# First modulation of a two-layer transformer block in two stages, with half a projection between them

### What does this kernel compute?

```python
c_act = jax.nn.silu(c)
mod = (c_act @ w_mod[l] + b_mod[l])[:, None, :]
sh1, sc1, g1, sh2, sc2, g2 = jnp.split(mod, N_MOD, axis=-1)
h = rms_norm(x) * (1 + sc1) + sh1
proj = h @ w_in          # its first 512 columns are "qkv" product c=0
```

### Which lines change?

The four chunks are made in the order (0,0), (1,0), (0,1), (1,1), so that after two of them shift and scale for k = 0 to 3 are known. `("vt",)` moves ahead of the third chunk. The first half of product c=0 (piece 0, k = 0 to 3, 24 matmuls) is made on TensorE between the second and the third chunk; the second half stays at its old place, behind the fourth. `mod_ready` is counted up twice, once a stage: ScalarE and VectorE apply j = 0 and 1 after the first, j = 2 and 3 after the second. In the list of transfers piece 0 goes ahead of the third chunk's halves, and piece 1 comes behind the fourth's. No instruction of arithmetic is taken out: one addition group fewer in one place, one `+ 1.0` more (two of 128x4 for one of 128x8).

```diff
--- before.py
+++ after.py
@@ -232,7 +232,7 @@
     return fill_at(s) is not None and fill_at(s)[1] == fill_at(s)[2] - 1
 
 
-FIRST_MODS = [(v, c) for v in (0, 1) for c in range(2)]
+FIRST_MODS = [(v, c) for c in range(2) for v in (0, 1)]
 
 
 def later_mods(l):
@@ -254,10 +254,11 @@
         self.add(("c",), "act")
         self.first_modulation(*FIRST_MODS[0])
         self.transposes("tr1", 0)
-        for v, c in FIRST_MODS[1:3]:
+        self.first_modulation(*FIRST_MODS[1])
+        self.add(("vt",), "acc")
+        self.add(("qkv_first", 0, 0), "acc")
+        for v, c in FIRST_MODS[2:]:
             self.first_modulation(v, c)
-        self.add(("vt",), "acc")
-        self.first_modulation(*FIRST_MODS[3])
         for l in range(L):
             if l:
                 self.transposes("tr1", l)
@@ -362,7 +363,8 @@
 
     def product(self, name, l, c):
 
-        self.add((name + "_first", l, c), "acc")
+        if (name, l, c) != ("qkv", 0, 0):
+            self.add((name + "_first", l, c), "acc")
         for j in range(2):
             self.add(("qkv", l, c, j) if name == "qkv" else (name, l, 2 * c + j),
                      "dve" if name in ("ya", "yl") else "act")
@@ -456,11 +458,16 @@
         self.items, self.last_read = [], []
         for l in range(L):
             if l == 0:
-                for v, c in FIRST_MODS:
+                for i, (v, c) in enumerate(FIRST_MODS):
+                    if i == 2:
+                        self.add(("qkv", 0, 0, 0), mix_done_key(0, MIX_AT["qkv", 0]))
                     for half in range(2):
                         self.add(("mod", 0, v, c, half), ("mr", 0, v, c))
             for c in range(3):
-                self.mix("qkv", l, c)
+                if l == c == 0:
+                    self.add(("qkv", 0, 0, 1), mix_done_key(0, MIX_AT["qkv", 0] + 1))
+                else:
+                    self.mix("qkv", l, c)
                 self.mod(l, c)
             for c in range(2):
                 self.mix("xr", l, c)
@@ -1327,9 +1334,9 @@
                     if half == 0:
                         done(mm)
 
-            def mix_nat(l, c, act):
-
-                for half in range(2):
+            def mix_nat(l, c, act, halves=(0, 1)):
+
+                for half in halves:
                     w = mix_weights(l, MIX_AT["qkv", c] + half)
                     for t in range(TT):
                         b = bank(("qkv", l, c, t)) if half else open_bank(("qkv", l, c, t))
@@ -1571,11 +1578,12 @@
             first_modulation(0)
             turn("tr1", 0, xn, "xn_ready", 0)
             first_modulation(1)
-            first_modulation(2)
             pe.wait_ge(sem("rows_landed"), 16 * L * 14)
             for i, n in enumerate((V1N, V1N, BMN, BMN, V2N)):
                 mm = pe.transpose(ps[:, 0, 96 * i + 16:96 * i + 16 + n], rows[0:n, i, :], ident[0:n, 0:n])
             done(mm)
+            mix_nat(0, 0, (hT_hi, hT_lo), (0,))
+            first_modulation(2)
             first_modulation(3)
 
             for l in range(L):
@@ -1600,7 +1608,7 @@
                         done(mm)
 
                 for c in range(3):
-                    mix_nat(l, c, h_split)
+                    mix_nat(l, c, h_split, (1,) if l == c == 0 else (0, 1))
                     modulation(l, c)
                 for c in range(2):
                     mix_T("xr", l, c, h_split)
@@ -2211,9 +2219,11 @@
 
                 if l:
                     round_piece(0)
-                act.wait_ge(sem("mod_ready"), 2 * l + 1 if l == 0 else 3)
+                act.wait_ge(sem("mod_ready"), 1 if l == 0 else 4)
                 scale, shift = modc[:, l, KD:2 * KD], modc[:, l, 0:KD]
                 for j in (0, 2):
+                    if l == 0 and j == 2:
+                        act.wait_ge(sem("mod_ready"), 2)
                     b = full(act, ("tr1", l, j))
                     for i in range(2):
                         k = 2 * j + i
@@ -2905,13 +2915,12 @@
                 dve.wait_ge(pe_done, value["mr", 0, *FIRST_MODS[i]])
                 dve.tensor_copy(mod_row[:, i], ps[:, i, :]).then_inc(sem("first_rows_copied"), 1)
 
-            for i in range(3):
+            for i in range(2):
                 copy_first_rows(i)
             dve.wait_ge(pe_done, value["vt",])
             for i, dst in enumerate((vt1[:, 0], vt1[:, 1], bmT[:, 0], bmT[:, 1], vt2)):
                 ins = dve.tensor_copy(dst, ps[:, 0, 96 * i + 16:96 * i + 16 + dst.shape[-1]])
             link(ins)
-            copy_first_rows(3)
 
 
             neg = small[:, 0:32].rearrange("p (l n) -> p l n", l=L)
@@ -2925,21 +2934,25 @@
             def mod_ready(name, l, at):
 
                 src = bmT[:, l, 0:16] if at == 0 else bmT[:, l, 24:40]
-                if (name, l) == ("mA", 0):
-                    for i in range(4):
-                        dve.wait_ge(pe_done, value["mc", 0, *FIRST_MODS[i]])
-                        ins = tt(modc[:, l, 4 * i:4 * i + 4], ps[:, i, 0:4], src[:, 4 * i:4 * i + 4], ALU.add)
-                    link(ins)
-                else:
-                    wait_emptied(dve, ("mf", l, 1 if at == 0 else 4, 1))
-                    link(tt(modc[:, l, at:at + 16], modc[:, l, at:at + 16], src, ALU.add))
+                wait_emptied(dve, ("mf", l, 1 if at == 0 else 4, 1))
+                link(tt(modc[:, l, at:at + 16], modc[:, l, at:at + 16], src, ALU.add))
                 ts(modc[:, l, at + 8:at + 16], modc[:, l, at + 8:at + 16], 1.0, ALU.add)\
                     .then_inc(sem("mod_ready"), 1)
-                dve.wait_ge(sem("mod_ready"), {("mA", 0): 1, ("mB", 0): 2, ("mA", 1): 3, ("mB", 1): 4}[name, l])
+                dve.wait_ge(sem("mod_ready"), {("mB", 0): 3, ("mA", 1): 4, ("mB", 1): 5}[name, l])
+
+            def first_mod_ready(c):
+
+                for v in range(2):
+                    i, to = 2 * c + v, KD * v + 4 * c
+                    dve.wait_ge(pe_done, value["mc", 0, v, c])
+                    ins = tt(modc[:, 0, to:to + 4], ps[:, i, 0:4], bmT[:, 0, to:to + 4], ALU.add)
+                link(ins)
+                ts(modc[:, 0, to:to + 4], modc[:, 0, to:to + 4], 1.0, ALU.add).then_inc(sem("mod_ready"), 1)
+                dve.wait_ge(sem("mod_ready"), c + 1)
 
             for l in range(L):
                 if l == 0:
-                    mod_ready("mA", 0, 0)
+                    first_mod_ready(0)
                 dve.memset(xrp[:, :, 0:2], 0.0)
                 dve.memset(xrp[:, :, 2 + T:PADDED], 0.0).then_inc(sem("pads_ready"), 1)
 
@@ -2958,6 +2971,10 @@
                     rest_of_piece(0)
                 scale, shift = modc[:, l, KD:2 * KD], modc[:, l, 0:KD]
                 for j in (1, 3):
+                    if l == 0 and j == 3:
+                        copy_first_rows(2)
+                        copy_first_rows(3)
+                        first_mod_ready(1)
                     b = full(dve, ("tr1", l, j))
                     for i in range(2):
                         k = 2 * j + i
```

### Where does the old version spend its time?

How to read it: one execution, slowest core, us unless ns; L and a number is a source line. 1 busy time by engine, 2 the same in 40 slices (tenths; PEclk the granted TensorE clock), 3 DMA queues, 4 the chain that set the end, 5 groups by cost and what they waited for, 6 DMA issues and landing times. The chain is left out here.

```text
span 2807.6 us, 39565 instructions
## 1 busy us (share of the span) xinstructions
PE 2740.4 (98%) x15736; PEld 2320.1 (83%) x15736; DVE 2005.1 (71%) x2112; ACT 1675.2 (60%) x1983; POOL 19.5 (1%) x44
## 2 busy tenths in 40 slices
PE   7999999999999999999999999999999999999998
PEld 5878999788978888888888888888867898867897
DVE  3766655586688989989898989986565556474555
ACT  3575544557467777777777777775454445353544
POOL 0000000000000000000000000001000000000000
PEclk8999999999999999999999999999999999999999
DMA  9847553856589999999999999985423454414452
GB/s 337 298 149 257 180 207 110 308 189 210 166 301 369 345 350 364 347 366 342 371 342 349 364 348 365 341 298 178 150 92 133 175 206 146 173 67 150 168 199 75
DMA packets 311131, 693.97 MB, mean 247 GB/s; under 512 B 7255, under 2 KB 26181, under 8 KB 310997
## 3 DMA queue, kind: packets, MB, share of 16 engines
q1 hardware_dynamic: 309184, 689.60, 68.5%
q0 software_dynamic: 1200, 2.29, 0.5%
q10 hardware_dynamic: 612, 0.18, 0.0%
HBM read 690.99 MB, written 1.05 MB: 246 GB/s over the span
## 5 line engine op out<-in xcount | busy, mean ns | idle before, releaser
L2704 DVE TENSOR_TENSOR ring_rest<-ring,weights_hi 128x2048 fp32r<-128x2048 f32 x270 | 608.5, 2284 | 10.1 <-ACT weights_hi L2031 8.3
L2031 ACT ACTIVATE weights_hi<-ring 128x2048 fp32r<-128x2048 f32 x270 | 516.7, 1916 | 135.7 <-PE ps L1762 71.0
L1760 PE MATMUL ps<-weights_hi,xg_hi 128*128 128x512 f32 x1008 | 402.3, 399 | 2.1 <-DVE xg_lo L2704 1.2
L1762 PE MATMUL ps<-weights_hi,xg_lo 128*128 128x512 f32 x1008 | 395.3, 392 | 0.0
L1761 PE MATMUL ps<-ring_rest,xg_hi 128*128 128x512 f32 x792 | 307.9, 389 | 0.0
L2031 ACT ACTIVATE arena<-ps 128x512 f32<-128x512 f32 (+6 forms) x307 | 157.3, 529 | 220.4 <-PE ps L1762 54.1
L1781 PE MATMUL ps<-weights_hi,hidden_split_moe 128*128 128x512 f32 x1008 | 282.9, 392 | 1.5 <-DVE hidden_split_moe L2704 1.2
L2704 DVE TENSOR_TENSOR ring_rest<-ring,mix_hi 128x2048 fp32r<-128x2048 f32 (+2 forms) x76 | 171.0, 2254 | 126.5 <-ACT mix_hi L2031 125.8
L2704 DVE TENSOR_TENSOR w_split<-ring,w_split 128x1024 fp32r<-128x1024 f32 x128 | 150.9, 1221 | 151.1 <-ACT w_split L2031 151.1
L2704 DVE TENSOR_TENSOR late_rest<-arena,weights_hi 128x2048 fp32r<-128x2048 f32 x108 | 245.4, 2285 | 5.5 <-ACT weights_hi L2031 4.3
L2031 ACT ACTIVATE weights_hi<-arena 128x2048 fp32r<-128x2048 f32 x108 | 206.9, 1917 | 65.4 <-PE ps L1762 35.5
(11 more groups left out here) (307 smaller groups left out, 5344.2 us busy)
## 6 DMA issues: line engine op xcount, KB each, us to landing
ring<-in_moe_w_gate_dram SPq DMA_DIRECT2D x54, 2048.0 KB, 8.0
ring<-in_moe_w_up_dram SPq DMA_DIRECT2D x45, 2048.0 KB, 8.0
ring<-in_moe_w_down_dram SPq DMA_DIRECT2D x36, 2048.0 KB, 7.9
ring<-in_mlp_w_dram SPq DMA_DIRECT2D x32, 2048.0 KB, 9.0
arena<-in_moe_w_down_dram SPq DMA_DIRECT2D x27, 2048.0 KB, 8.0
ring<-in_w_mod_dram SPq DMA_DIRECT2D x48, 1024.0 KB, 9.0
ring<-in_w_in_dram SPq DMA_DIRECT2D x48, 1024.0 KB, 5.9
arena<-in_moe_w_up_dram SPq DMA_DIRECT2D x18, 2048.0 KB, 8.0
```

Source lines behind the costliest of these rows:

```text
L1760: pe.matmul(b, xg_hi[:, k, :], hi[:, i, :], start=(k == 0), stop=False)
L1762: mm = pe.matmul(b, xg_lo[:, k, :], hi[:, i, :], start=False, stop=(k == KD - 1))
L2031: return act.activation(o, i, func, **kw)
L2704: return dve.tensor_tensor(o, a, b, op)
```

### What were the times without the change?

| | |
|---|---|
| median of three runs | 2812.05 us |
| the profiled execution's own time | 2809.37 us |
| its span, first to last instruction | 2807.6 us |
| TensorE busy | 2740.4 us (98%) |
| VectorE busy | 2005.1 us (71%) |
| ScalarE busy | 1675.2 us (60%) |
| mean granted TensorE clock | 0.994 |
| HBM read | 690.99 MB |

### What happened to the run time?

The kernel needs nearly the same time, 0.33% more.

The changed kernel takes **2822.68 us** (median of 7), the kernel before 2812.05 (median of 7 with the runs added beside it): a ratio of **1.0033, 95% interval 1.0022 to 1.0044**, or 9.3 us slower (0.0033 x 2812; 6.2 to 12.4 by the interval, and 10.6 as the difference of the two medians). The forecast was 2819.9 and slower by 7.8. In two later groups of runs, each with both kernels on one chip, the changed kernel stood at 1.0030 and 1.0034.

What follows compares the result with a forecast made beforehand. TensorE, busy 98% of the span, was taken as the bound, so everything follows the first product's end. Second stage +5.4 and half clock +2.4 gave +7.8 us, a median of 2819.9; the 8-in-10 range was 2814 to 2826.

Steps and rivals of the forecast that it cites:

- First stage and first half: Start of product c=0: ScalarE starts at 27.1 instead of 35.95, TensorE's first half runs from 33.0 to 41.1.
- Chunks three and four: On TensorE behind the first half: two chunks at 3.79 us end at 48.65, ScalarE goes on at 49.1.
- rival C: Chunks three and four run at half clock too: +1.9 us a chunk, +11.6 in all, 2823.7; chance 0.12.
- Second stage: Piece 1 queues behind the second `mod_ready` wait: 6.18 us from 49.1, second half at 55.3 against 49.92, +5.4 us.
- Clock: TensorE idle 6.6 us before the second half, so about 12 matmuls at half clock: +2.4 us, bounds 0 and 4.8.
- Rival A: The second half starts at full clock: only +5.4 us, 2817.4, within 0.2%; chance 0.12.
- The rest: SyncE's later loads of pieces 2 and 3, piece 2 split at 60.3, before TensorE needs it: cost 0.
- Sum and rivals: Whole kernel: 5.4 + 2.4 = +7.8 us, a median of 2819.9; the forecast's own chance 0.65.
- Rival B: Loss partly absorbed in TensorE's waits from 130 to 163 us, up to 2.3 us back: +5.5; chance 0.08.
- Rival D: Faster: an engine takes work past a blocked instruction, second half at 41.1, 8.8 us earlier, 2803.3; chance 0.03.
- The signs of being wrong: 25th matmul before 52, its wait ended by `h` not piece 1, or shift at 60 us differing from the end's.
- From 63 on every step about 8 us later: Expected in the profile after: all steps from 63 us to the end about 8 us later than before.

Runs made afterwards that it cites:

- Experiment 1: The changed kernel with piece 1 rounded, and its rest made, ahead of the second stage's wait for `mod_ready`; ratio 1.0014 against the kernel before.
- Experiment 4: The changed kernel with the first half of product c=0 put back behind the fourth chunk and one row copy moved on VectorE; ratio 0.9997 against the kernel before.
- experiment 2: The changed kernel with 18 unread identity matmuls on TensorE between the fourth chunk and the second half; ratios 1.0028 and, run again, 1.0022 against the kernel before.
- experiment 7: Both kernels run again unchanged for second profiles; changed against before 1.0030, medians 2818.41 and 2810.99 us.

### Why was the prediction right?

**First stage and first half.** Forecast: ScalarE at 27.1, first matmul 33.0, end of the half 41.1. Three profiles gave the first matmul at 33.8, 32.0 and 34.5; in the one shown ScalarE starts at 27.94. From the start of ("vt",) to ScalarE are 2.52 us (25.42 to 27.94), against 2.5 in the forecast (24.6 to 27.1): that sum was right. What the step left out is that the second chunk can start later and run in part at half clock: in this profile it began at 20.98, and its row matmuls took 2.70 us in place of the 1.92 of the earlier trace rows, at a clock of 0.57 from 20.2 to 23.0 us. ("vt",) then followed the columns at once, 0.8 us behind the assumed 24.6 and inside the bounds given for it.

**Chunks three and four.** Forecast 3.79 each at full clock; they took 7.5 us (42.21 to 49.71). Right, and rival C (both at half clock) fell.

**Second stage.** The 6.18 us between ScalarE's start and matmul 25 measured 6.37 (50.16 to 56.53), and the wait was ended by the piece's rest, as the prediction asked. Experiment 1 shows the step directly: with piece 1 out of that queue the wait fell by 3.8 us. Experiment 4 shows what it rests on: the same arithmetic and order of transfers, with the half behind the fourth chunk, have no such wait.

**Clock.** Forecast +2.4; measured 1.8, 2.8 and 1.5, against the second half of the kernel before (5.6 us). Rival A (the clock holds) fell in all three profiles. The rule of the Trainium skill (TensorE: Matmul & The Clock Gate, section on HAM oscillation) that idle gaps bring the half rate back agrees with this. But the two profiles of experiment 2, with dummies ahead of 2.69 and 2.70 us of idle time, came out once at full clock and once at half. When a gap brings the half clock, and when not, these runs do not settle.

**The rest.** The loads of pieces 2 and 3 were costed at nothing because the late second half hid them. That was right for this kernel, and experiment 4 shows the price that I had left as "the difference": once the cover was gone, 3.7 of 4.7 us.

**Sum and rivals.** By the marks, the changed kernel is 6.8 us later on average (63.3 against 56.5, three and two profiles); in the medians 8.4 to 9.6 (0.0030 and 0.0034 of 2811). The forecast of +7.8 lies between. Term by term, from the same averages: matmul 25 is 4.7 us later (55.7 against 51.0; forecast 5.4), and the second half takes 2.1 us more (7.6 against 5.6; forecast 2.4). So both terms have the right cause and nearly the right size, and both are a little too large. That the sum fits a single ratio so well is in part luck: the starting point, 49.92, was 52.00 in the second profile of the same kernel. The 1.6 to 2.8 us between marks and medians are not explained; the marks rest on five executions in which those of one kernel differ by up to 2.1 us. Rival B (absorbed from 130 to 163 us) fell: in the same work of the changed kernel, 8.4 us on, TensorE waits for 2.3 us (33.0 - 30.70 from 138.4 to 171.4), as much as in the earlier trace rows, and the shift of the same matmul is 8.8 us at 238 us, against 8.4 at the mark. Rival D fell with the 6.82 us of waiting. The range held the time.

**The signs of being wrong.** Two did not show: no 25th matmul began before 52, and the wait ahead of it was ended by piece 1 in all three profiles. The third did in the first profile: the shift is 8.4 us at the mark and 13.3 at the end, not the same. Of the difference, 5.4 us arise in the feed-forward, and experiment 7 shows them to be that execution's: in the second pair of profiles the shift is 4.6 us at the mark and 6.6 at the end. "From 63 on every step about 8 us later" thus did not hold for the one trace in which it was to be read.

### What carries over to other kernels?

Work moved forward into an idle gap of an in-order engine pushes back what stood behind the gap: if that is the start of another chain (here chunks three and four, then the second stage), count that chain anew from the end of the moved work, with every instruction that now queues behind its wait. Split first, then look at what the old overlap covered: piece 1's rounding cost nothing for as long as it ran beside the first half. The better use of a two-stage input was to leave the order of the consumer alone and let the early stage shorten the road to it, and to look for the transfer that is then late next. It took away the loss; its gain over the kernel before was 0.13% in one group of runs and 0.08%, not told from nothing, in the other.

### What did the runs show that I had not expected?

The half clock moves from one execution to the next. In the first profile of the kernel before, TensorE had it while it waited and for the first 5.3 us of the product. In the second it ran at half clock from 24 to 48 us, though busy for 9.9 of the first 11.6 us, and the mark came 2.1 us later:

```profile
24.00:35.60 11.60, 9.90 (x45) 3.37 (x45) 1.47 (x6) 0.00 (x0) 0.00 (x0) 0.51 1.05 387
35.60:48.00 12.40, 5.18 (x19) 4.26 (x16) 8.24 (x21) 7.00 (x10) 0.00 (x0) 0.50 1.05 387
```

Part of that busy time is the half clock itself, at which the same matmuls take longer (eight row matmuls 1.94 us in place of 1.06). A high busy share was thus no promise of full clock in this profile; whether the kind of matmul matters was not tried. Far from the change, from 770 to 810 us in the routing, the mean clock was 0.96 in the first profile of the kernel before and 0.91 in its second, and 0.91, 0.83 and 0.83 in the three of the changed kernel, whose work stands some 10 us later there.

And in 2 of 13 profiles the feed-forward's matmuls were 4% slower at a granted clock of 1.00, which from the first profile of the kernel before to that of the changed one made 165.0 us (326 to 491) into 170.4 (335.6 to 506): 5.4 of the 13.3 us between their spans. What decides the pitch was not found, nor was it followed up what gives back some 2 us behind 506, where the shift was 15.
